# Reordering the gate loads and slots of a weight ring in a hybrid attention and mixture-of-experts block

## The edit

The gate items are put into the order of loads two steps ahead of the step that uses them, and their products are done in steps 8, 9, 12 and 13 of a pair (before: 8, 10, 12, 14), those of w_ple in step 15. A slot is given to the next item in the order in which slots come free, and no longer in the order of loads. A tenth item is loaded early, into a part of the buffer `gates`, for which the two halves of ln1's scale and shift now share one buffer one after the other. TensorE turns the second half of x after 2 units of the first chunk, not after 4. VectorE signals the mask of the chosen experts ahead of the normalisation of their weights, and the filler products ahead of it are 25, not 30. The last load of w2 is issued in two halves, each with a semaphore of its own. VectorE does the second half of the hidden layer ahead of the addition of the gated embedding.

```diff
-GATED = 4
+WRITTEN = 4
+PANEL_OF = {pair: j for j, pair in enumerate((1, 2, 3, 4))}
+GATE_STEPS = (8, 9, 12, 13)
+PLE_STEP = 15
@@ expert_items
-            if pair >= 1 and u in (8, 12):
-                items.append(("g", pair - 1, (u - 8) // 4))
-            if pair >= 1 and u == 14:
-                items.append(("p", pair - 1))
+            if pair in PANEL_OF:
+                if u + 2 in GATE_STEPS[::2]:
+                    items.append(("g", PANEL_OF[pair], GATE_STEPS[::2].index(u + 2)))
+                if u + 2 == PLE_STEP:
+                    items.append(("p", PANEL_OF[pair]))
@@
-FIRST_SLOTS = [7, 3, 4, 5, 6, 1, 2, 0, 8]
-LENT = (5, 6, 7, 8)
+FIRST_SLOTS = [7, 9, 3, 4, 5, 6, 1, 2, 0, 8]
+LENT = (5, 6, 7, 8, 9)
+def released(n):
+    if n >= N_ITEMS:
+        return (1 + WRITTEN) * STEPS + n - N_ITEMS
+    item = ITEMS[n]
+    if item[0] == "e":
+        return item[1] * STEPS + item[2]
+    pair = [q for q in PANEL_OF if PANEL_OF[q] == item[1]][0]
+    return pair * STEPS + (GATE_STEPS[2 * item[2] + 1] if item[0] == "g" else PLE_STEP) + 0.5
@@ item_slots
-    free = [(s, None) for s in FIRST_SLOTS]
+    free = [(n - 100, s, None) for n, s in enumerate(FIRST_SLOTS)]
     for n in range(N_ITEMS + 2 * STEPS):
-        s, b = free[n]
+        free.sort(key=lambda f: f[0])
+        _, s, b = free.pop(0)
...
-            free.append((s, n))
-        if n < N_ITEMS and ITEMS[n] == ("p", GATED - 1):
-            free.append((5, "x1"))
+            free.append((released(n), s, n))
+        if n < N_ITEMS and ITEMS[n] == ("p", NP_ - 1):
+            free.append((released(n) + 0.1, 5, "x1"))
@@ sync: early loads
             sp.wait_ge(units_used, 4 * K_MOE)
-            load_item(8)
+            load_item(1)
...
-            for h in range(2):
-                ln1_half(h)
+            ln1_half(0)
+            load_item(9)
+            sp.wait_ge(x1_ready, 1)
+            ln1_half(1)
@@ sync: the last loads of w2
-                for e in range(2):
-                    sp.dma_start(item_kn(N_ITEMS + u, width, CW * e, CW),
-                                 rows(w2[0][NE - 2 + e], k0, nk, c0, width)).then_inc(experts_in[ITEM_SLOT[N_ITEMS + u]], 16)
+                parts = ((0, nk),) if c < len(LAST_W2) - 1 else ((0, nk // 2), (nk // 2, nk))
+                for half, (a, b) in enumerate(parts):
+                    for e in range(2):
+                        sp.dma_start(item_kn(N_ITEMS + u, width, CW * e, CW)[:, a:b, :], rows(w2[0][NE - 2 + e], k0 + a, b - a, c0, width)
+                                     ).then_inc(experts_in[ITEM_SLOT[N_ITEMS + u]] if len(parts) == 1 else last_in[half], 16)
@@ tensor
-                if n % 4 == 0:
-                    pe.wait_ge(x_in[n // 4], 16 * TT)
-                    transpose_x(X, range(n, n + 4), X_BANKS)
+                if n in (0, 2):
+                    pe.wait_ge(x_in[n // 2], 16 * TT)
+                    transpose_x(X, range(2 * n, 2 * n + 4), X_BANKS)
...
-            turn_over(30)
+            turn_over(25)
...
-                    if panel is not None and u in (8, 10, 12, 14):
-                        if u == 8:
+                    if panel is not None and u in GATE_STEPS:
+                        if u == GATE_STEPS[0]:
                             pe.wait_ge(acc_written, it(8, 0))
                             pe.wait_ge(lo_ready, H_P + 1)
-                        ple_gate(panel, (u - 8) // 2)
-                        if u == 14:
-                            ple(panel)
+                        ple_gate(panel, GATE_STEPS.index(u))
+                    if panel is not None and u == PLE_STEP:
+                        ple(panel)
@@ vector: route
-                link(dve.tensor_tensor(tge(r_mask), tge(r_rank), r_gm.unsqueeze(2).broadcast_to([P, TT * NG, EPG]), ALU.mult))
+                dve.tensor_tensor(tge(r_mask), tge(r_rank), r_gm.unsqueeze(2).broadcast_to([P, TT * NG, EPG]),
+                                  ALU.mult).then_inc(mask_ready, 1)
+                dve.wait_ge(mask_ready, 1)
                 link(dve.tensor_tensor(r_g, r_pr, r_mask, ALU.mult))
...
-                dve.tensor_tensor(te(r_g), te(r_g), r_w.unsqueeze(2).broadcast_to([P, TT, NE]), ALU.mult).then_inc(mask_ready, 1)
...
@@ vector: pair_steps
                     for n in range(GATE_UNITS):
                         gate_lo(panel, n)
+                hidden(it, 1)
+                if panel is not None:
                     dve.wait_ge(acc_written, it(8, 0))
                     ple_add(panel)
-                hidden(it, 1)
```

More of the change, by code:

```diff
@@ L71, in expert_items @@
     items = []
-    for pair in range(1 + GATED):
+    for pair in range(1 + WRITTEN):
         for u in range(STEPS):
             items.append(("e", pair, u))
-            if pair >= 1 and u in (8, 12):
-                items.append(("g", pair - 1, (u - 8) // 4))
-            if pair >= 1 and u == 14:
-                items.append(("p", pair - 1))
+            if pair in PANEL_OF:
[3 more added lines that the diff above has]
+                    items.append(("p", PANEL_OF[pair]))
     return items
@@ L251, in build @@
         PH, PL = [SR_[:, 512 * i:512 * i + 512].rearrange("q (k t) -> q k t", t=SEQ) for i in range(2)]
-        g1h = (S_, gates[:, 1, 0:4, :].rearrange("q a b -> q (a b)"))
-        b1h = (PT_, gates[:, 1, 4:8, :].rearrange("q a b -> q (a b)"))
+        g1h, b1h = S_, PT_
         gT = gbT[:, 0, :, :].rearrange("q c i -> q (c i)")
@@ L323, in build @@
         x_back = sem("x_back")
+        last_in = [sem("last_in0"), sem("last_in1")]
         const_in = sem("const_in")
@@ L384, in looped @@
         def looped(i):
-            return lambda per, extra: i * per + ((GATED + 1) * per + extra)
+            return lambda per, extra: i * per + ((WRITTEN + 1) * per + extra)
         H_Y, H_M, H_X1, H_P = 8, 12, 16, 24
@@ L396, in build @@
         slot_at += [wide(X[:, :, :]), W32[:, :, :, :].rearrange("q a b c -> q (a b c)")]
+        slot_at += [gates[:, :, :, :].rearrange("q r k t -> q (r k t)")[:, KT * SEQ // 2:KT * SEQ // 2 + PW]]
         def slot(k):
@@ L456, in load_item @@
                 if ITEM_BEFORE[n] == "x1":
-                    sp.wait_ge(units_used, U_MOE + GATED * GATE_UNITS)
+                    sp.wait_ge(units_used, U_MOE + NP_ * GATE_UNITS)
                 elif ITEM_BEFORE[n] is not None:
@@ L482, in _ @@
                         if k == K_M + 8:
-                            load_item(1)
+                            load_item(2)
                         if k == K_M + 13:
                             sp.wait_ge(lo_ready, H_Y + 4)
-                            load_item(2)
+                            load_item(3)
             for j in range(NP_):
@@ L492, in _ @@
                         sp.wait_ge(units_used, 4 * K_O)
-                        load_item(3)
+                        load_item(4)
                     if k == K_O + 10:
-                        load_item(4)
+                        load_item(5)
             assert k == K_MOE
-            for n in range(5, 8):
-                sp.wait_ge(wl_ready, 4 * (K_MOE - RING + 2 * (n - 4)))
+            for n in range(6, 9):
+                sp.wait_ge(wl_ready, 4 * (K_MOE - RING + 2 * (n - 5)))
                 load_item(n)
             sp.wait_ge(units_used, 4 * K_MOE)
-            load_item(8)
+            load_item(1)
             sp.wait_ge(ev_dve, P_O + NP_ + 1)
@@ L506, in ln1_half @@
                 c = slice(h * (D // 2), (h + 1) * (D // 2))
-                sp.dma_start(g1h[h], ln1_g[:, c].partition_broadcast(P).rearrange("p a d -> p (a d)")).then_inc(gb_in, 16)
-                sp.dma_start(b1h[h], ln1_b[:, c].partition_broadcast(P).rearrange("p a d -> p (a d)")).then_inc(gb_in, 16)
+                sp.dma_start(g1h, ln1_g[:, c].partition_broadcast(P).rearrange("p a d -> p (a d)")).then_inc(gb_in, 16)
+                sp.dma_start(b1h, ln1_b[:, c].partition_broadcast(P).rearrange("p a d -> p (a d)")).then_inc(gb_in, 16)
             sp.wait_ge(z_used, NP_)
-            for h in range(2):
-                ln1_half(h)
+            ln1_half(0)
+            load_item(9)
+            sp.wait_ge(x1_ready, 1)
+            ln1_half(1)
             for n in range(len(FIRST_SLOTS), N_ITEMS):
@@ L518, in pair_loads @@
                 for u in range(steps):
-                    sp.wait_ge(weights_used, i * STEPS + ((GATED + 1 + between) * STEPS + u - RING_LOOP + 1))
+                    sp.wait_ge(weights_used, i * STEPS + ((WRITTEN + 1 + between) * STEPS + u - RING_LOOP + 1))
                     load_step(N_ITEMS + u, pair, u)
-            with sp.Fori(0, NPAIR - 2 - GATED) as i:
-                pair_loads(i + (GATED + 1), i)
+            if NPAIR - 2 > WRITTEN:
+                with sp.Fori(0, NPAIR - 2 - WRITTEN) as i:
+                    pair_loads(i + (WRITTEN + 1), i)
             sp.wait_ge(routed, 1)
-            n_rest = sp.value_load(n_more_t[0:1, 1:2], min_val=NPAIR - 2 - GATED, max_val=NPAIR * MAXPASS - 2 - GATED)
```

(61 more changed lines are left out.)

## What the kernel has to compute

```python
h = x @ w_in[i]                                   # 2048 x 8448
qa, ka, va, qb, kb, vb, ga, gb = jnp.split(h, SPLITS, axis=-1)
ya = band_attention(qa, ka, va, WIN_PREV, bias_a, attn_sinks)     # 16 heads, 2 key heads
yb = band_attention(qb, kb, vb, BAND_PREV, bias_b, None)          # 16 heads
merged = jax.nn.sigmoid(ga) * (ya @ w_pa[i]) + jax.nn.sigmoid(gb) * (yb @ w_pb[i])
x = layer_norm(ALPHA * x + merged @ w_o[i], ln1_g[i], ln1_b[i])

combine = grouped_top2_combine(xt, w_router, b_router)            # 2 of 16 experts for each token
for e in range(N_EXPERTS):
    he = jax.nn.silu(xt @ w1[i, e]) * (xt @ w3[i, e])             # 2048 x 1024 each
    moe = moe + combine[:, e:e + 1] * (he @ w2[i, e])             # 1024 x 2048
ple = jax.nn.sigmoid(x @ w_ple_gate[i]) * (p[i] @ w_ple[i])       # 2048 x 2048, 256 x 2048
x = layer_norm(ALPHA * x + moe + ple, ln2_g[i], ln2_b[i])
```

## The kernel as it stood

| | before |
|---|---|
| time, median of 3 | 1652.17 us |
| profiled execution, time | 1651.45 us |
| its span | 1649.6 us |
| TensorE busy | 1566.4 us (95%) |
| VectorE / ScalarE busy | 588.9 / 449.1 us |
| bytes moved | 540.86 MB |
| chain that ended last | PE 77%, DMA 20% |

### Its profile

The page is one execution under the profiler, slowest core; times in us unless marked ns, Lnnn a source line. Parts: engine busy times, 40 slices in busy tenths (PEclk is TensorE's granted clock), DMA queues, the critical chain, the costliest instruction groups (busy, mean ns, idle before and its releaser), DMA issues.

```text
span 1649.6 us, 17919 instructions
## 1 busy us (share of the span) xinstructions
PE 1566.4 (95%) x7374; PEld 890.2 (54%) x7374; DVE 588.9 (36%) x1058; ACT 449.1 (27%) x850; POOL 71.6 (4%) x78
## 2 busy tenths in 40 slices
PE   9999999999999999999999999999999988989875
PEld 7888877777788887343453453363354233232221
DVE  4555566656676666211221230221211101110105
ACT  4444455555655443100120130130021010010000
POOL 1100022322100000000000000000000000000000
PEclk9999999999999999999999999999999999999998
DMA  9855654454475846899999999999999999999996
GB/s 331 280 187 178 191 163 137 152 201 153 151 269 183 294 161 228 346 424 427 416 392 429 417 422 419 424 416 408 422 418 425 427 424 426 428 424 425 428 411 258
DMA packets 108798, 540.86 MB, mean 328 GB/s; under 512 B 7656, under 2 KB 10408, under 8 KB 77488
## 3 DMA queue, kind: packets, MB, share of 16 engines
q1 hardware_dynamic: 107136, 533.36, 82.0%
q0 software_dynamic: 1152, 4.24, 0.7%
q10 hardware_dynamic: 432, 2.16, 0.4%
HBM read 537.60 MB, written 2.15 MB: 327 GB/s over the span
## 4 chain that ended last, share of the span: by engine, by line
PE 77%; DMA 20%; DVE 1%; issue 1%; ACT 0%; SPq 0%; POOL 0%; DVEq 0%
PE PS L863 38%; PE PS L1133 17%; DMA ring<-in_w 14%; PE PS L1148 10%; PE PS L1110 3%; DMA ring<-in_w_ple_gate 3%; DMA QKT<-in_w_ple_gate 2%; PE PS L1175 1%; DMA XH_too<-in_w 1%; PE PS L955 1%; PE PS L976 1%; PE PS L966 1%; PE PS L1199 1%; PE PS L900 1%; DMA ring<-in_w_in 0%
## 5 line engine op out<-in xcount | busy, mean ns | idle before, releaser
L863 PE MATMUL PS<-W,XH 128*128 128x512 f32 x1536 | 485.9, 398 | 11.9 <-DVE W L1603 11.9
L1297 DVE TENSOR_TENSOR W<-ring,W 128x512 fp32r<-128x512 f32 x392 | 271.6, 700 | 189.3 <-ACT W L586 185.9
L863 PEld LDWEIGHTS PS<-W,XH 128*128 128x128 f32 x1536 | 287.3, 190 | 88.2 <-issue 25.4
L586 ACT CAST W<-ring 128x512 fp32r<-128x512 f32 x392 | 242.1, 621 | 227.1 <-PE PS L863 224.4
L863 PE MATMUL PS<-W,XL 128*128 128x512 f32 x768 | 302.3, 394 | 0.0
L1133 PE MATMUL PS<-ring,gates 128*64 128x512 f32 x1152 | 261.3, 597 | 18.9 <-DMA ring<-in_w 18.9
L1133 PEld LDWEIGHTS PS<-ring,gates 128*64 128x64 f32 x1152 | 78.3, 136 | 190.1 <-issue 149.5
L863 PEld LDWEIGHTS PS<-W,XL 128*128 128x128 f32 x768 | 145.8, 190 | 31.5
L1133 PE MATMUL PS<-QKT,gates 128*64 128x512 f32 x688 | 155.9, 597 | 6.1 <-DMA QKT<-in_w 5.8
L1659 DVE TENSOR_TENSOR X<-PS,X 128x512 f32<-128x512 f32 x56 | 38.7, 692 | 224.8 <-PE PS L1175 224.8
L1148 PE MATMUL PS<-ring,gates 128*64 128x512 f32 x464 | 102.9, 594 | 2.7 <-issue 2.5
(11 more groups left out here) (229 smaller groups left out, 919.5 us busy)
## 6 DMA issues: line engine op xcount, KB each, us to landing
ring<-in_w SPq DMA_DIRECT2D x72, 2048.0 KB, 19.7
QKT<-in_w SPq DMA_DIRECT2D x43, 2048.0 KB, 18.7
ring<-in_w_in SPq DMA_DIRECT2D x66, 1024.0 KB, 5.3
ring<-in_w SPq DMA_DIRECT2D x64, 1024.0 KB, 12.6
QKT<-in_w SPq DMA_DIRECT2D x56, 1024.0 KB, 13.6
XH_too<-in_w SPq DMA_DIRECT2D x10, 2048.0 KB, 24.1
ring<-in_w_o SPq DMA_DIRECT2D x16, 1024.0 KB, 5.1
ring<-in_w_pa SPq DMA_DIRECT2D x8, 1024.0 KB, 5.4
```

Source lines behind the costliest of these rows:

```text
L586: act.copy(WH[:, n % UBUF, :], slot(d)[:, UNIT * q:UNIT * q + UNIT]).then_inc(wh_ready, 1)
L863: mm = pe.matmul(ps[:, t, :], a, b, start=(first and q == 0 and i == 0), stop=(last and q == count - 1 and i == 2), skip_group_check=True)
L1297: dve.tensor_tensor(WL[:, n % UBUF, :], slot(d)[:, UNIT * q:UNIT * q + UNIT], WH[:, n % UBUF, :].bitcast(F32), ALU.subtract).then_inc(wl_r ...
```

## Forecast, written ahead of the run

It took TensorE as the bound up to 650 us and transfers of expert weights from about 690 us; 3.2 + 1.4 + 3.0 = 7.6 us of gain gave 1644.6 us, range 1639.5 to 1649.5.

## Measured

Run time went up by 0.68%.

| | before | after |
|---|---|---|
| time, median | 1652.16 us (4 runs, 1651.53 to 1653.98) | 1663.99 us (4 runs, 1661.27 to 1665.59) |
| profiled execution, its span | 1649.6 us | 1659.5 us |
| start of the first pair of experts | 648.72 us | 646.09 us |
| four gated pairs (from the last four w2 steps of pair 0 to those of pair 4) | 532.9 us | 544.5 us |

The changed kernel is slower: ratio 1.0068, 95% interval 1.0051 to 1.0086. The forecast was 1644.6 us (1639.5 to 1649.5), faster. The third line is read from the chain of waits; the fourth is the distance between the pieces of 64 products of L1148 (L1170 after) that start at 732.65 and 1265.53 us before, and at 730.02 and 1274.52 us after. From there to the end the changed kernel takes 0.9 us more (384.98 us, not 384.07 us): 2.6 us won, 11.6 us and 0.9 us lost, together the 9.9 us by which the spans differ.

The account below looks back on a forecast made before the run.

Parts of the forecast that it names:

- the gate loads and slots: Gated pairs: slots held by w_ple_gate items stall the issue queue; returning slots in order of release should recover some 3 us.
- The short DMA stall: Gated pairs: DMA share fell to 0.85 and 0.88 in two stretches of 10 us, 2.7 us together.
- The counter-case that was named: Gated pairs: early gate items and bunched products stall each of four pairs 2 to 3 us, 1655 us; slower had 0.05.
- Ahead of the experts: Before about 650 us: earlier turning of x and fewer fillers shift TensorE and every ring slot's release by 3.2 us.
- The routing: Choice of experts: five of 30 filler products fewer, 1.1 us; the mask no longer waits for the normalisation of weights.
- The start: First chunk: turning x's second half after unit 2 removes 2.1 us of wait; 0.45 us of transposes stay.
- The tenth load: Early loads: one 2 MiB item fewer in the saturated stretch, its first issue one step later: 4.9 - 3.5 = 1.4 us.
- The halves of the last transfer: End of kernel: halving gives nothing, since TensorE is the chain behind the last DMA wait.

## Review

### Why the prediction was wrong

- **The main cause: the first gate item of each gated pair, loaded two steps ahead, costs 10 us.** With the loads alone put back to their own step, the changed kernel fell from 1664.0 to 1653.9 us; with the products spread again as well, to 1650.3 us, against 1651.6 us for the kernel before. With only the first of the three loads moved ahead again, it was back at 1662.0 us. The ring has five slots, so an item is issued when the one five places ahead of it is used. With the gate item now ahead of step 7's weights in the order, these are issued when step 3 is done, and no longer when step 2 is; in the second gated pair the gate item (issued at 892.6 us) lands at 913.6 us and they land at 918.5 us, one transfer of 4.9 us behind it, with the DMA share at 1.00. TensorE has three steps of 4.65 us to do in the 21.1 us from their issue to their landing, and then waits for 5.0 to 5.6 us, where before it had four steps and waited for 2.8 to 3.2 us ahead of the gate products. The step that is no longer done during the transfer is done later: the chain of TensorE between two such waits grew from 111.2 to 115.2 us in the second gated pair, and the DMA goes short in it (share 0.93 over 50 us). Whether it is the slot or the 2 MiB transferred ahead of step 7's weights that delays them is not separated: no run gave the gate item a slot of its own.
- **The step that failed: a gain of 3 us was put on the gate loads and slots, because the gated pairs were taken as bound by transfers, so that what TensorE waits for "by itself is worth nothing there".** The gated pairs grew from 532.9 to 544.5 us instead. Of these 11.6 us, 8.7 us are more idle time of TensorE (25.6 us, not 16.9 us). The forecast read the DMA share of 1.0 as the bound, but in the gated pairs the two engines are nearly even. In the second one, of 131.1 us, TensorE was busy for 127.4 us, and the 55.05 MB of a pair (26 items of 2 MiB and one of 0.5 MiB) take an estimated 128.6 us at the 428 GB/s of the stretch without gate work. That TensorE's time counts there is shown by the changed kernel with 20 idle products in the wait: it moves the same bytes by the same order of loads, and with step 7's products at full clock it is 8.9 us faster.
- **Slots in order of return brought nothing measurable by themselves.** With the gate work placed as before, the four gated pairs took 530.5 us instead of 532.9 us, and all of the difference is in the first pair (133.7 us, not 136.3 us): 1.6 us of it is the earlier landing of its first gate item, 1.0 us are its first 24 gate products, at 7.4 us instead of 8.3 us (all 24 take 5.7 us at full clock). The other three pairs took 396.9 us, against 396.6 us. The short DMA stall was not cured either: the share fell to 0.82 for 5 us from 855 us on, where before it fell to 0.71 for 5 us from 860 us on. Such stalls were not what set the period of a pair. But together with loads ahead the order of return is needed: in the order of loads the same kernel took 1700.8 us.
- **The clock was left out.** At the wait for step 7's weights TensorE stands idle for 5.0 to 5.6 us, the granted clock falls to about half (0.54 and 0.50 in windows of 5 us of the second and third pair; the lower level is 1.2 GHz), and step 7's products take 5.1, 5.2, 5.7 and 6.1 us in the four pairs, where full clock gives 3.65 us: 7.5 us in all. Twenty idle products in that wait kept the full clock and brought 8.9 us (1664.0 to 1655.1 us). This is mostly not a cost of the change: before, the clock fell too in three of four pairs, at the wait for the gate item, and the first 24 gate products took 8.3, 5.7, 7.3 and 7.3 us, 5.9 us over full clock in all. The net cost of the clock is thus an estimated 1.6 us of the 11.6 us. The Trainium skill, page "TensorE: Matmul & The Clock Gate", section "HAM oscillation — how this bites in real kernels", tells of the same pattern, a wait for transfers ahead of each tile that puts the engine back to half its clock each time. The trace of the changed kernel agrees: the fall follows the wait in all four pairs, and work put into the wait removes it. In the kernel before, one of the four waits, of 2.8 us, passed without a fall.
- **The counter-case that was named had the direction, not the mechanism.** It held that a gate item that occupies its slot for longer, with bunched products that delay the slots behind it, could bring 1655 us by stalls of 2 to 3 us in each pair. The longer held slot is part of what happened, but it acts ahead of the gate products, as a wait of TensorE at step 7, and not behind them. Bunching costs some 3.5 us by the medians (1653.9 against 1650.3 us, and 1664.0 against 1660.7 us), which is not clear of noise; its path stays open.
- **Ahead of the experts: 3.2 us were forecast, 2.6 us came in the trace** (first pair at 646.09, not 648.72 us). The routing gave 0.9 us of 1.1 (from the last products of w_o to the gather 20.1 us, not 21.0). The start gave 1.0 us of 2.1 (the first dense products start at 26.38, not 27.33 us): the 0.45 us that were taken for the transposes were 4 of 16. The other 0.8 us came in the dense products between, where neither of the two acts, and may be chance: the seven traced kernels with this start and routing begin the first pair between 646.1 and 648.3 us. The chain of waits of the changed kernel has all 16 transposes, 1.75 us:

```profile
11.40 3.11 PE PS L922 x24
14.51 1.75 PE PS L897 x16
16.26 8.62 PE PS L922 x72
```

- **The tenth load fits its 1.4 us**: with the gate work placed as before, the first gate item landed at 787.3 us, not 791.0 us; 2.1 us of these 3.7 us are the earlier start of the pair, and 1.6 us remain. No run leaves the tenth load out alone, so this is not shown apart. The halves of the last transfer gave nothing, as forecast: from the last wait to the end both kernels take about 38.1 us (1611.54 to 1649.6, and 1621.34 to 1659.5).

### What to carry to other kernels

A small ring couples two engines that are each nearly full, and a DMA share of 1.0 over most of a stretch does not say that the other engine's order is free: find the one wait that the chain passes through in each period, and count how many steps the consumer has while it lasts. Loading an item earlier than its use puts its slot and its transfer ahead of items that are used before it: here one such item in each of four pairs cost 10 us. A wait of TensorE can cost more than its length, because the products behind it can run at half clock.

### What the runs showed of the hardware

The clock does not fall at every wait, and the length of the wait alone does not say at which. In the second gated pair of the kernel before, TensorE stood idle between 923.4 and 926.2 us, the windows show a granted clock of 1.00, and 24 gate products took 5.72 us. In the third pair it stood idle for 2.78 us, as long, and they took 7.30 us. In the three pairs with a fall they took 7.3 us or more, with 0.66 to 0.70 in the windows around. The changed kernel with its gate loads at their own step had a wait of 3.18 us without a fall, and one of 2.75 us with one (0.71). The periods differ by the same amount: 131.05 us without a fall, 132.6 us with one (1035.90 to 1168.48). That idle products in a wait make a kernel 8.9 us faster was not expected in that size; 7.5 us are the slow products of step 7, and what makes the rest is not settled.
